# Stick-breaking attention: modulation chunks computed on VectorE in an earlier phase, two mixture banks, and the weights' product on GpSimd

**Trace summary.** One profiled execution on the slowest core, in us unless ns is written; L12 is line 12 of the kernel. 1 busy time (PEld: TensorE's weight loads), 2 busy tenths in 40 slices (PEclk: granted clock), 3 DMA queues, 4 the chain that ended last, 5 costly groups with the idle time before them and its releaser, 6 DMA issues. The chain is left out here.

```text
span 1839.8 us, 23822 instructions
## 1 busy us (share of the span) xinstructions
PE 1741.2 (95%) x9717; PEld 1065.8 (58%) x9718; DVE 780.5 (42%) x1131; ACT 504.0 (27%) x648; POOL 88.4 (5%) x101
## 2 busy tenths in 40 slices
PE   6999999999999988999899988999999999999999
PEld 6874763343333332333233332596799988569998
DVE  6976642211221212212121212567854467766454
ACT  4426411000110000001000000534644453555442
POOL 8400000000000000000000000202000000000000
PEclk9999999999999999999999999999999999999999
DMA  8879899999999999999999999864475535776551
GB/s 290 290 270 336 316 403 428 427 427 427 427 427 427 428 428 427 428 427 428 427 427 428 427 429 427 319 216 150 160 236 192 189 139 183 282 268 209 191 193 48
DMA packets 134512, 598.12 MB, mean 325 GB/s; under 512 B 17472, under 2 KB 17632, under 8 KB 109584
## 3 DMA queue, kind: packets, MB, share of 16 engines
q1 hardware_dynamic: 126912, 591.45, 81.1%
q10 hardware_dynamic: 6704, 3.15, 0.6%
q0 software_dynamic: 800, 2.11, 0.4%
HBM read 595.58 MB, written 1.11 MB: 324 GB/s over the span
## 5 line engine op out<-in xcount | busy, mean ns | idle before, releaser
L176 DVE TENSOR_TENSOR wl<-raw,wh 128x2048 fp32r<-128x2048 f32 x125 | 285.7, 2316 | 78.9 <-ACT wh L170 78.7
L170 ACT ACTIVATE wh<-raw 128x2048 fp32r<-128x2048 f32 x126 | 237.0, 1915 | 162.1 <-PE banks L218 101.1
L1548 DVE COPY hid<-banks 128x512 f32<-128x512 f32 x32 | 22.1, 691 | 504.1 <-PE banks L1495 504.1
L253 PE MATMUL banks<-xth,wh 128*128 128x256 f32 x800 | 224.7, 281 | 5.1 <-DVE xtl L691 3.7
L253 PE MATMUL banks<-xtl,wh 128*128 128x256 f32 x800 | 223.9, 280 | 0.0
L253 PE MATMUL banks<-xth,wl 128*128 128x256 f32 x800 | 223.9, 280 | 0.0
L1495 PE MATMUL banks<-moe_halves,xs 128*64 128x512 f32 x832 | 188.8, 599 | 10.4 <-DMA moe_halves<-in_w_exp_in 10.4
L253 PEld LDWEIGHTS banks<-xth,wh 128*128 128x128 f32 x800 | 150.9, 189 | 6.7 <-issue 5.4
L253 PEld LDWEIGHTS banks<-xth,wl 128*128 128x128 f32 x800 | 150.9, 189 | 0.0
L253 PEld LDWEIGHTS banks<-xtl,wh 128*128 128x128 f32 x800 | 150.7, 188 | 0.2
L1495 PEld LDWEIGHTS banks<-moe_halves,xs 128*64 128x64 f32 x832 | 56.6, 137 | 128.5 <-issue 102.6
(11 more groups left out here) (409 smaller groups left out, 2309.0 us busy)
## 6 DMA issues: line engine op xcount, KB each, us to landing
moe_halves<-in_w_exp_in SPq DMA_DIRECT2D x52, 2048.0 KB, 41.1
raw<-in_mlp_w SPq DMA_DIRECT2D x64, 1024.0 KB, 6.3
moe_left<-in_w_exp_in SPq DMA_DIRECT2D x26, 2048.0 KB, 38.4
raw<-in_w_exp_in SPq DMA_DIRECT2D x25, 2048.0 KB, 42.3
moe_halves<-in_w_exp_out SPq DMA_DIRECT2D x24, 2048.0 KB, 43.3
raw<-in_ada_w SPq DMA_DIRECT2D x38, 1024.0 KB, 7.6
moe_gates<-in_w_exp_in SPq DMA_DIRECT2D x13, 2048.0 KB, 40.9
raw<-in_w_exp_out SPq DMA_DIRECT2D x13, 2048.0 KB, 41.3
```

Source lines behind the costliest of these rows:

```text
L170: act.activation(c.wh[:, slot], c.raw[:, slot], ACT.Copy).then_inc(c.high_ready, 1)
L176: dve.tensor_tensor(c.wl[:, slot], c.raw[:, slot], c.wh[:, slot].bitcast(F32), ALU.subtract).then_inc(c.low_ready, 1)
L253: mm = pe.matmul(out, w[:, slot, k, cols], x[:, k0 + k, :], start=first and k == 0 and j == 0 and b % 2 == 0, stop=last and k == CK - 1 an ...
L1548: dve.tensor_copy(c.hid[:, 1, :], c.bank[hid_banks(c, par) + 1]).then_inc(it.up_kept, 1)
```

**Old kernel.**

| what | value |
|---|---|
| time, median of 3 | 1840.67 us |
| the profiled execution: time / span | 1841.64 / 1839.8 us |
| TensorE busy, whole span | 1741.2 us (95%) |
| granted TensorE clock, whole span | 0.998 of full speed |
| first feed-forward, 1400 to 1450 us: TensorE / VectorE / ScalarE busy, DMA share | 50.00 / 27.95 / 22.07 us, 0.53 |
| attention loop, 1585 to 1635 us: TensorE / VectorE / ScalarE / GpSimd busy, DMA share | 47.76 / 31.97 / 29.11 / 0.00 us, 0.95 |
| the same stretch: bytes per second, granted clock | 343 GB/s, 1.00 |
| behind it, 1650 to 1700 us: TensorE / VectorE / ScalarE busy, DMA share | 48.01 / 34.72 / 27.38 us, 0.55 |

**Task.**

```python
c_act = jax.nn.silu(c)
for layer in range(2):
    mod = c_act @ ada_w[layer] + ada_b[layer]          # 1024 x 6144 weights
    shift1, scale1, gate1, shift2, scale2, gate2 = split(mod, 6)
    h = rms_norm(x, norm_mix[layer]) * (1 + scale1) + shift1
    y = mixer_conv_hgrn(h, ...) if layer == 0 else mixer_stick_breaking(h, ...)
    x = x + gate1 * y
    h = rms_norm(x, norm_mlp[layer]) * (1 + scale2) + shift2
    x = x + gate2 * (square(relu(h @ mlp_w1[layer])) @ mlp_w2[layer])

# stick breaking, 16 heads of 64, for each block of 128 queries:
z = q @ k.T * scale                                    # key before query only
log_one_minus = where(mask, log_sigmoid(z) - z, 0)
later = reverse_cumsum(log_one_minus) - log_one_minus
o = where(mask, exp(log_sigmoid(z) + later), 0) @ v
```

**Change tried.** The sixteen late chunks are loaded in the first feed-forward into two buffers of their own. VectorE multiplies each by the activated vector's columns and adds them up per panel (four passes over 128x512 a chunk). In the attention's first unit TensorE sums these over partitions with a selector matrix (8 matmuls) into bank 7; copy, fold and bias follow in units 0 and 1. The loop holds no modulation product any more. The mixture alternates between banks 6 and 7, `mix` waits for the unit two before, and one small matmul on the identity (`keep_busy`) stands ahead of each of the first 14. GpSimd makes the product of sigmoid and scan, and the scan has two buffers. One of the key copies moves behind the first `split`. In layer 0 the feed-forward's loop on VectorE and on the load queue is unrolled.

```diff
+LATE = 16
-          ("w_qkv_2", 12), ("out_c_first", 2), ("mod1b", PANEL * STICK_MOD), ...
+          ("w_qkv_2", 12), ("out_c_first", 2), ("mod1b", PANEL * STICK_MOD - LATE), ...
+def late_chunk_dve(c, dve, j):
+    p, h = j // PANEL, j % PANEL
+    dve.wait_ge(c.given_loaded[j % 2], 16 * ((GIVEN + j) // 2 + 1))
+    for k in range(CK):
+        scale, rows, total = c.silu[:, h * CK + k, PANELS - 1:PANELS], c.late_in[:, j % 2, k], c.late_sums[p]
+        if h == 0 and k == 0:
+            x = dve.tensor_scalar(total, rows, scale, None, ALU.mult)
+        else:
...
+            x = dve.scalar_tensor_tensor(total, rows, scale, total, ALU.mult, ALU.add)
+        if k < CK - 1:
+            linked(c, dve, x)
+    x.then_inc(c.given_taken, 1)
+def late_select_pe(c, pe, part):
+    pe.wait_ge(c.given_taken, GIVEN + LATE)
...
+    for p in range(panels):
+        g = p % CK
+        mm = pe.matmul(c.bank[7][g * GROUP:g * GROUP + GROUP, :],
+                       c.selector[:, STICK_MOD - 1 - p:STICK_MOD - 1 - p + GROUP], c.late_sums[p], ...)
+    mm.then_inc(c.given_added, 1)
# phase_mlp, layer 0, VectorE
+                    for late in ((0, 1), (2,))[p]:
+                        if not last_phase:
+                            late_chunk_dve(c, dve, 5 * i + late)
...
+                    if not last_phase and j % 2:
+                        late_chunk_dve(c, dve, 5 * i + 3 + j // 9)
# phase_stick, GpSimd
+            for u in range(units):
+                w = width(u)
+                pool.wait_ge(swept, u + 1)
+                b = beta[:, u % 3, :, 0:w]
+                pool.tensor_tensor(b, b, later[:, u % 2, :, 0:w], ALU.mult).then_inc(weighed, 1)
# TensorE
             def mix(u):
+                if u >= 2:
+                    pe.wait_ge(kept, ATTENDED + u - 1)
+                if u == 1:
+                    pe.wait_ge(part.done, 1)
+                if u < units - 2:
+                    keep_busy(c, pe, c.bank[6 + u % 2], 1)
                 pe.wait_ge(keyed, ATTENDED + u + 1)
-                if u >= 1:
-                    pe.wait_ge(kept, ATTENDED + u)
...
                 if u == 0:
+                    pe.wait_ge(c.qk_kept, KT // 2 + 3)
+                    late_select_pe(c, pe, part)
+                if u == 2:
                     pe.wait_ge(c.qk_kept, KT)
-                mod_chunk(c, pe, part, u)
...
+                if u == 1:
+                    pe.wait_ge(c.summed, part.number)
+                    pe.matmul(c.bank[7][0:GROUP, :], c.fold[:, :], part.sums, start=True, stop=True).then_inc(c.folded, 1)
...
-            mod_fold_pe(c, pe, part)
# VectorE, weigh(u)
-                if u >= 1:
-                    dve.wait_ge(weighed, ATTENDED + u)
+                if u >= 2:
+                    dve.wait_ge(weighed, ATTENDED + u - 1)
...
-                b = beta[:, u % 3, :, 0:w]
-                dve.tensor_tensor(b, b, later[:, :, 0:w], ALU.mult).then_inc(weighed, 1)
...
             for u in range(units):
                 weigh(u)
+                if u == 0:
+                    dve.wait_ge(c.given_added, GIVEN // PANEL + 1)
+                    dve.tensor_copy(part.sums, c.bank[7]).then_inc(c.summed, 1)
+                if u == 1:
+                    dve.wait_ge(c.folded, part.number)
+                    dve.wait_ge(part.loaded, 16)
+                    dve.tensor_tensor(part.rows, c.bank[7][0:part.count, :], part.rows, ALU.add).then_inc(part.done, 1)
```

More of the change, by code:

```diff
@@ L485, in phase_in @@
     c_loaded = c.sem("c_loaded")
-    silu_zero = c.sem("silu_zero")
+    silu_zero = c.silu_zero = c.sem("silu_zero")
     silu_step = c.silu_step = c.sem("silu_step")
@@ L505, in phase_in @@
     outs = [c.qka[:, 0], c.qka[:, 1], c.va, c.qkb[:, 0], c.qkb[:, 1], c.vb]
-    given_loaded = [c.sem(f"given_loaded{i}") for i in range(2)]
+    given_loaded = c.given_loaded = [c.sem(f"given_loaded{i}") for i in range(2)]
     c.given_taken = c.sem("given_taken")
-    given_added = c.sem("given_added")
+    given_added = c.given_added = c.sem("given_added")
     selector = c.mod_cols[:, 1, 0:PANELS - 1 + GROUP]
@@ L1961, in make_second @@
     c.first_ss = c.sb("first_ss", [P, TT], ctx=c.two)
+    c.selector = c.sb("late_selector", [P, STICK_MOD - 1 + GROUP], ctx=c.two)
     c.x_ready = c.sem("x_ready")
@@ L2013 @@
 BEFORE = 2
+LATE = 16
 SECOND = (("w_in_ab_2", 14), ("mod1c", PANEL * SCAN_MOD - BEFORE), ("w_out_ab_2", 4), ("mlp0", 32),
-          ("w_qkv_2", 12), ("out_c_first", 2), ("mod1b", PANEL * STICK_MOD), ("out_c_last", 2), ("mlp1", 32))
+          ("w_qkv_2", 12), ("out_c_first", 2), ("mod1b", PANEL * STICK_MOD - LATE), ("out_c_last", 2), ("mlp1", 32))
 AB_ORDER = (0, 1, 2, 3, 4, 6, 5)
@@ L2028, in static_source @@
             if name == "mod1b":
-                return ada_source(c, 1, SCAN_MOD * PANEL + k)
+                return ada_source(c, 1, SCAN_MOD * PANEL + LATE + k)
             if name in ("mlp0", "mlp1"):
@@ L2736, with late_load @@
 QUARTER = 8
+def late_chunk_dve(c, dve, j):
+    if j >= LATE:
+        return
+    p, h = j // PANEL, j % PANEL
[5 more added lines that the diff above has]
+        else:
+            if k == 0:
+                dve.wait_ge(c.given_taken, GIVEN + j)
+            x = dve.scalar_tensor_tensor(total, rows, scale, total, ALU.mult, ALU.add)
+        if k < CK - 1:
+            linked(c, dve, x)
+    x.then_inc(c.given_taken, 1)
+def late_load(c, sp, j):
+    if j >= LATE:
+        return
+    if j >= 2:
+        sp.wait_ge(c.given_taken, GIVEN + j - 1)
+    sp.dma_start(c.late_in[:, j % 2], ada_source(c, 1, SCAN_MOD * PANEL + j)).then_inc(c.given_loaded[j % 2], 16)
+def late_select_pe(c, pe, part):
+    pe.wait_ge(c.given_taken, GIVEN + LATE)
+    pe.wait_ge(c.silu_zero, 5)
+    panels = LATE // PANEL
+    for p in range(panels):
+        g = p % CK
+        mm = pe.matmul(c.bank[7][g * GROUP:g * GROUP + GROUP, :],
+                       c.selector[:, STICK_MOD - 1 - p:STICK_MOD - 1 - p + GROUP], c.late_sums[p],
+                       start=p < CK, stop=LATE == part.chunks and p >= panels - CK, skip_group_check=True)
+    mm.then_inc(c.given_added, 1)
 def make_mlp(c):
@@ L2760, in phase_mlp @@
         al = c.sb(f"act_l{layer}", [P, KT, S], F32R, ctx=local)
+        if layer == 0:
+            c.late_in = c.sb("late_in", [P, 2, CK, COLS], ctx=local)
+            late = c.sb("late_sums", [P, STICK_MOD - 1, COLS], ctx=local)
+            c.late_rows = late[0:STICK_MOD, STICK_MOD - 2]
+            c.late_sums = [late[:, p] for p in range(STICK_MOD - 2)] + [c.gate[:, 0, h * COLS:h * COLS + COLS]
+                                                                        for h in range(2)]
         def panel_banks(p):
@@ L2769, in load, with _ @@
                            mlp_source(c, layer, i + q, j))
[L2771 to L2777, removed]
-                    load_chunk(c, sp, W + n, (W + n) % RING, static_source(c, W + n))
+            if last_phase:
+                with sp.Fori(0, QUARTERS - 1) as i:
+                    for j in range(LOADED, QUARTER):
+                        load(i, 0, j)
+                    for j in range(LOADED):
+                        load(i, 1, j)
+                for n in range(n_chunks - QUARTER + LOADED, n_chunks):
+                    load_chunk(c, sp, W + n, (W + n) % RING, static_source(c, W + n))
+                return
+            late_load(c, sp, 0)
+            late_load(c, sp, 1)
+            for n in range(LOADED, n_chunks + LOADED):
+                load_chunk(c, sp, W + n, (W + n) % RING, static_source(c, W + n))
+                for late in {7: (2, 3), 1: (-1,), 3: (0,), 5: (1,)}.get(n % QUARTER, ()):
+                    late_load(c, sp, 5 * (n // QUARTER) + late)
+        @block.gpsimd
+        def _(pool):
+            if layer == 0:
+                pool.memset(c.selector[:, :], 0.0).then_inc(c.silu_zero, 1)
+                pool.wait_ge(c.silu_zero, 4)
+                pool.memset(c.selector[:, STICK_MOD - 1:STICK_MOD], 1.0).then_inc(c.silu_zero, 1)
         @block.scalar
@@ L2828, in quarter @@
                     low_of(j)
-            with dve.Fori(0, QUARTERS - 1) as i:
-                quarter(i, True)
+                    if not last_phase and j % 2:
+                        late_chunk_dve(c, dve, 5 * i + 3 + j // 9)
+            if last_phase:
+                with dve.Fori(0, QUARTERS - 1) as i:
+                    quarter(i, True)
+            else:
+                for i in range(QUARTERS - 1):
+                    quarter(i, True)
             quarter(QUARTERS - 1, not last_phase)
@@ L2888, in phase_qkv @@
     normed = c.sem("head_normed")
-    qk_turned = c.sem("qk_turned")
+    qk_turned = c.qk_turned = c.sem("qk_turned")
     qk_kept = c.qk_kept = c.sem("qk_kept")
@@ L2939, in _ @@
                     t = p // 2 - 1
-                    for b in range(4):
+                    for b in range(4) if t == 0 else (0, 1, 3):
                         act.wait_ge(qk_turned, 4 * t + b + 1)
@@ L3019, in phase_stick @@
```

(38 more changed lines are left out.)

**Predicted.** The prediction took the stick-breaking loop's chain of TensorE work and streamed-chunk waits as the bound, then one unit's ring. Gains 1.5 + 2.0 - 0.5 = 3 us of 1840.67 gave 1837.7 us, range 1832.5 to 1843.

**Effect.** The kernel needs nearly the same time, 0.33% more.

The changed kernel takes 1847.21 us (median of 20 runs, 1840.92 to 1851.62) against 1840.73 us before (20 runs, 1838.53 to 1844.62). The ratio is 1.0033, 95% interval 1.0026 to 1.0041: slower by 0.33%. Its runs scatter over 11 us, those of before over 6. The profiled execution took 1847.69 us; its span is 1845.9 us, at a mean granted clock of 0.991.

A forecast was written before the change was run, and what follows sets the result against it.

The forecast's parts named there:

- The likeliest case of the prediction: Whole kernel: 1837.7 us, 3 us faster; chances 0.38 faster by over 0.2%, 0.49 within it, 0.13 slower.
- TensorE keeps its clock: Attention loop and output product: the 3 us sum counted no fall of TensorE's granted clock once the chunks leave.
- the strongest way to the other side: Loop and output product: TensorE idles without the chunks, its clock falls, some 1848 us; all slower outcomes 0.13.
- VectorE's 16 chunks fit into its waits and cost nothing: First feed-forward: about 3 us per chunk, five per quarter of some 45 us; added 15 us mostly in waits, counted nothing.
- A pair of units takes 5.0 instead of 5.2 us: Attention loop: each pair of units about 5.0 us rather than 5.2, some 1.5 us won over the loop.
- one unit's ring: Attention loop: sigmoids, scan, product, transposes, copy and ScalarE's next sigmoids of that width set the pace without the chunks.
- 0.71 us won: Loop: the transposes' wait after the product, behind TensorE's chunk and mixture, 1604.13 to 1604.84 us, goes.
- 0.59 lost: Loop: moving the product from VectorE, 0.69 us, to GpSimd, 1.28 us, gives back 0.59 us.
- perhaps 0.1 lost: Loop: one more semaphore hop for the product on GpSimd gives back perhaps 0.1 us.
- Contention would only eat the 1.5 us: Loop: contention between GpSimd and the scans would cost no more than the loop's 1.5 us gain.
- The fold and last chunk leave the end, 2.0 us: End of loop: last chunk, 1.07 us, and fold, 0.98 us, leave the TensorE chain, 2.0 us won.
- the selection costs 0.5 at the start: Start of loop: selection, fold and row addition between the first units give back about 0.5 us.

**Why the prediction was wrong.**

The prediction was 1837.7 us, 3 us faster, and the change made the kernel 6.5 us slower. The main cause is the clock of TensorE in the attention loop: in two profiles of the changed kernel it fell to half at about 1608 and 1605 us, and a pair of units then took 6.68 us instead of 5.20. The times of single runs show the same: of 30 runs of the changed kernel, the 12 with a mean granted clock of 0.996 or more over the whole execution took 1840.9 to 1844.6 us (median 1842.5), and the 18 at 0.994 or less took 1844.7 to 1851.6 (median 1848.3). The second cause is a late load in the first feed-forward, 2.6 to 4.4 us. With both taken away, by taking the chunks two places later on VectorE and by a second identity matmul ahead of each mixture, the kernel took 1836.67 us, 4 us less than before the change. The likeliest case of the prediction held neither; point by point:

- **TensorE keeps its clock.** This was the step that failed most. The forecast named the fall as the strongest way to the other side, with 1848 us, but gave all slower outcomes together a chance of 0.13 only. In the loop TensorE had been busy 9 to 10 of 10 us before the change; after it, 7.3 of 10 until the clock fell. With two identity matmuls instead of one ahead of each mixture it was busy 8.5 to 8.7 of 10, the clock stayed at 1.00, and the stretch of the loop and the output product took 65.9 us instead of 72.9 (1.1 us of it came of a faster product on GpSimd), the kernel 1840.98; with the product back on VectorE it was busy 8.6 to 9.0, the clock held too, and the stretch took 61.9, the kernel 1837.31. In no run of these two kernels was the mean clock below 0.996. So neither GpSimd's product nor the lack of the modulation products lets the clock fall by itself. What the two kernels share is less idle time on TensorE: 0.65 and 0.48 us at its longest in a pair, where the changed kernel has 1.33. Whether the length of the idle times counts or their share, these runs do not separate. The Trainium skill ("TensorE: Matmul & The Clock Gate", Part 1, What's actually happening) says that the clock is gated by how busy the array has lately been and that the gate's rhythm does not start with the kernel. These traces agree: the fall came at about 1605, 1607, 1608 or 1622 us in four profiles whose loops before it were alike, and the changed kernel's runs spread from 1840.9 to 1851.6 us. What the fall costs, from rows: without it the loop and output product should take about 67.1 us, an estimate (4.7 to the first wide sigmoid, 36.5 from there to the last at full clock, 25.9 behind it), so 5.8 and 7.4 us in the two profiles.
- **VectorE's 16 chunks fit into its waits and cost nothing.** They do fit, but the first of them stood too early. Its load was issued behind a weight load and landed at 1339.5 us, VectorE stood 4.8 us for it and then worked 6 us on two chunks, with the square and two low parts behind it in its list. TensorE waited 2.7 us for it, and as its clock was 0.67 in the 5 us that followed, the 96 products behind the wait took 24.2 instead of 22.4 us: 4.4 together. In the second profile of the changed kernel the clock stayed up, and the loss was 2.6 us. With all chunks taken two places later on VectorE, the stretch from the end of layer 0's output product to the end of the QKV product took 259.6 us, as before the change, instead of 264.1, and the kernel 1840.99. An average of busy time (27.95 of 50 us) had hidden the place.
- **A pair of units takes 5.0 instead of 5.2 us.** The mechanism, one unit's ring through sigmoid, scan, product, transposes and copy, was right at full clock; the sizes were not. The forecast's own terms, 0.71 us won, 0.59 lost and perhaps 0.1 lost, leave 0.02 us a pair and not 0.2; by them the whole sum would have been 1.6 us and not 3. GpSimd took 1.49 us for the product, not the 1.28 of the row that the forecast used, and 0.07 us passed ahead of it. At full clock the pair took 5.20 us, and the loop 36.5 us from first to last wide sigmoid against 36.05: 0.4 lost, not 1.5 won. On VectorE the product took 0.69 us and the pair 4.35. The Trainium skill ("GPSIMD Engine Reference", 4.1 Engine selection) gives elementwise work to VectorE and puts GpSimd at about half its speed for two inputs. The 1.49 against 0.69 us agree.
- **Contention would only eat the 1.5 us.** The narrow scan did become slower beside GpSimd's product: it took 0.41 us with the product on VectorE, and with it on GpSimd 0.81 and 0.83 us in two loops that kept all or most of their clock. But the chain of waits runs through the wide scan, which took 0.68 us as before, so no loss of time by this is shown. The Trainium skill ("GPSIMD Engine Reference", 8 Key points) says that GpSimd shares its SBUF interfaces with VectorE and that they contend where a VectorE instruction has two inputs in SBUF, as this scan does. The slower scan agrees.
- **The fold and last chunk leave the end, 2.0 us; the selection costs 0.5 at the start.** Both were near. At full clock the part from the last wide sigmoid to the end of the output product was 25.9 us against 28.1 before, 2.2 us less, and the start grew by 0.3 us.

The pair of 5.22 us from which the forecast went was itself an average over four later pairs, some of which waited for streamed chunks. The wide sigmoid behind that of 1601.02 us came in the kernel before at

```profile
1606.03 0.59 ACT L3140 ACTIVATE beta<-banks 128x512 f32<-128x512 f32 x1
```

which makes 5.01 us for a pair without such a wait. That 5.22 less 0.02 gives the measured 5.20 is luck: the base was 0.21 us too long, and the product was taken 0.21 us too short.

Not settled is why GpSimd's wide product took 1.49 us with one identity matmul and 1.26 us with two, beside the same scan.

**What to carry to other kernels.**

Where TensorE loses work and then waits on another engine in each round of a loop, as here, its clock can fall: before taking work away, work out how long TensorE will then stand idle in each round of the loop, and what the rounds and the work behind them would take at half clock. If an engine gets work moved into a phase where it is idle on average, look at where its list first meets that work, and when its load can be issued at the earliest. A product on a slower engine is cheap only outside the ring that sets the pace.

**What the runs showed of the hardware.**

The clock fell in a loop whose idle times on TensorE were short, the longest 1.3 us in a pair of 5.20 us, and it held where the longest was 0.65 or 0.48 us. Once fallen it stayed at 0.50 for more than 20 us (1608 to 1631 us in one profile of the changed kernel, 1605 to 1636 in the other) though TensorE's records then filled 4.7 to 5.0 of each 5 us, and it rose only after the output product's matmuls had begun. In the feed-forward a stand of 2.7 us was followed by 5 us at 0.67, and one of 2.4 us in another execution of the same kernel by no fall: the clock stayed at 1.00. Where a fall comes in one execution and not in the next, a profile shows one draw, and only the spread of the times shows what it costs.
